# Moving the prompt's output products to steps 2, 4, 6 and 7 of the memory-attention loop, and the second tile's logits between the sample tile's output products

**Profiler page.** How to read it: one execution, slowest core, us unless ns; L and a number is a source line. 1 busy time by engine, 2 the same in 40 slices (tenths; PEclk the granted TensorE clock), 3 DMA queues, 4 the chain that set the end, 5 groups by cost and what they waited for, 6 DMA issues and landing times.

```text
span 1490.5 us, 21884 instructions
## 1 busy us (share of the span) xinstructions
PE 1442.8 (97%) x8238; PEld 715.5 (48%) x8239; DVE 555.4 (37%) x1257; ACT 306.9 (21%) x674; POOL 46.0 (3%) x58
## 2 busy tenths in 40 slices
PE   8999999999999989999999999999999999999996
PEld 6877777656886633333333333333333333333332
DVE  4266552013132473434334333333434334334234
ACT  1145654110013431111111111111111111111112
POOL 0010000330000000000000000000000000000000
PEclk9999999999999979999999999999999999999998
DMA  9423786832432589999999999999999999999994
GB/s 290 136 70 113 148 250 217 276 97 85 155 113 72 198 317 428 428 428 429 429 429 428 428 429 429 428 397 418 429 428 429 429 429 429 429 428 429 429 428 193
DMA packets 81998, 483.48 MB, mean 324 GB/s; under 512 B 16080, under 2 KB 45040, under 8 KB 55328
## 3 DMA queue, kind: packets, MB, share of 16 engines
q1 hardware_dynamic: 67760, 471.78, 77.9%
q0 software_dynamic: 3168, 9.11, 2.7%
q10 hardware_dynamic: 11024, 1.96, 0.8%
HBM read 475.16 MB, written 4.65 MB: 322 GB/s over the span
## 4 chain that ended last, share of the span: by engine, by line
PE 79%; DMA 18%; DVE 1%; ACT 1%; issue 1%; SPq 0%; DVEq 0%; ACTq 0%
PE bank L533 74%; DMA ring<-in_w_gu 16%; DMA ring<-in_cache_fox_k 1%; PE bank L1286 1%; PE bank L1206 1%; PE bank L701 1%; DMA ring<-in_w_in 1%; PE bank L1069 0%; PE bank L807 0%; PE bank L712 0%; PE bank L916 0%; PE bank L547 0%; DVE xr L2020 0%; PE bank L1139 0%; PE bank L1087 0%
## 5 line engine op out<-in xcount | busy, mean ns | idle before, releaser
L533 PE MATMUL bank<-ring,hT 128*64 128x512 f32 (+3 forms) x3648 | 807.9, 564 | 15.1 <-DMA ring<-in_w_gu 14.0
L533 PEld LDWEIGHTS bank<-ring,hT 128*64 128x64 f32 (+1 forms) x3648 | 302.6, 144 | 436.0 <-issue 387.4
L1978 DVE SCALAR_TENSOR_TENSOR xr<-bank,probTs,xr 128x512 f32<-128x512 f32 x198 | 139.3, 745 | 231.2 <-PE bank L533 231.2
L533 PE MATMUL bank<-hT,ring 128*128 128x384 f32 x384 | 124.7, 486 | 1.0 <-ACT ring L2230 1.0
L2015 DVE TENSOR_TENSOR mlaT<-bank,foxT 128x512 f32<-128x512 f32 x33 | 22.8, 692 | 224.5 <-ACT foxT L2384 224.5
L2378 ACT ACTIVATE probTs<-hT 128x512 f32<-128x512 f32 x33 | 20.8, 629 | 412.6 <-DVE hT L1997 412.6
L533 PEld LDWEIGHTS bank<-hT,ring 128*128 128x128 f32 x384 | 72.7, 190 | 50.9 <-issue 1.2
L533 PE MATMUL bank<-ring 128*128 128x256 f32 (+7 forms) x434 | 86.4, 399 | 2.0 <-DMA ring<-in_w_in 2.0
L533 PE MATMUL bank<-foxT 64*128 64x512 bf16 x600 | 82.1, 379 | 0.8 <-ACT foxT L2384 0.8
L533 PEld LDWEIGHTS bank<-ring 128*128 128x128 f32 (+3 forms) x434 | 61.7, 173 | 15.6 <-issue 5.3
L2384 ACT CAST foxT<-bank 128x512 bf16<-128x512 f32 x33 | 19.3, 586 | 215.7 <-PE bank L533 215.7
(11 more groups left out here) (336 smaller groups left out, 1260.9 us busy)
## 6 DMA issues: line engine op xcount, KB each, us to landing
ring<-in_w_gu SPq DMA_DIRECT2D x128, 2048.0 KB, 24.2
ring<-in_w_down SPq DMA_DIRECT2D x64, 2048.0 KB, 26.6
ring<-in_w_in SPq DMA_DIRECT2D x14, 1024.0 KB, 8.7
ring<-in_cache_fox_k SPq DMA_DIRECT2D x8, 1024.0 KB, 8.0
ring<-in_cache_fox_v SPq DMA_DIRECT2D x8, 1024.0 KB, 8.9
ring<-in_cache_mla_ckv SPq DMA_DIRECT2D x8, 512.0 KB, 4.8
ring<-in_w_out SPq DMA_DIRECT2D x4, 1024.0 KB, 5.2
ring<-in_cache_mem_k SPq DMA_DIRECT2D x8, 512.0 KB, 3.3
```

The source lines that it names most:

```text
L533: return pe.matmul(o, l, r, start=start, stop=stop, skip_group_check=True)
L1978: v.scalar_tensor_tensor(x, sums[i % 2][:, :], gate_e[:, i // 2, e], x, ALU.mult, ALU.add).then_inc(shares_added, 1)
```

**Starting point.**

| what | before |
|---|---|
| median time | 1490.24 us |
| profiled execution: its time, its span | 1492.38 us, 1490.5 us |
| TensorE busy | 1442.8 us, 97% |
| VectorE busy | 555.4 us, 37% |
| ScalarE busy | 306.9 us, 21% |
| chain that ended last | TensorE 79%, DMA 18% |
| DMA rate in nearly every slice from slice 16 of 40 on | 428 GB/s |
| load queue's wait for the routing table (L1360) | 13.7 us |
| loop's steps 2 to 9 on TensorE | 487.6 to 524.3 us |
| last two output products on TensorE | 524.56 to 534.64 us |
| first expert's products begin | 551.1 us |

**Task.**

```python
# T = 256 prompt tokens and 8 x 16 sample tokens: three tiles of 128 rows, D_MODEL 1024
def cross_attend(h, mk, mv, p):            # 4 heads of 128, 256 memory rows per sequence
    q = (h @ p['w_xq']).reshape(B, T, X_HEADS, X_HEAD_DIM)
    s = jnp.einsum('bthd,bmhd->bhtm', q, mk).astype(jnp.float32) * X_SCALE
    pr = jax.nn.softmax(s, axis=-1)
    o = jnp.einsum('bhtm,bmhd->bthd', pr.astype(mv.dtype), mv).reshape(B, T, X_WIDTH)
    return o @ p['w_xo']

def residual_tail(x, mix, mk, mv, p):
    x = x + mix
    x = x + cross_attend(rmsnorm(x, p['g_x']), mk, mv, p)
    h = rmsnorm(x, p['g_ffn'])
    return x + moe(h)      # logits = h @ w_router + b_router, top 4 of 32 experts, each
                           # a 1024 x 2048 and a 1024 x 1024 product in float32
```

**Patch.** On TensorE and VectorE the prompt's four output products and their additions go from steps 2, 3, 4, 5 to steps 2, 4, 6, 7. The second tile's transposes go from step 7 to step 9, with ScalarE's squares and the copies of that tile; its logits go from step 8 to between the sample tile's two output products. VectorE takes the second tile's logits and choice after the addition of the first of these products.

```diff
-        CROSS_AT = {2: (0, 0), 3: (0, 1), 4: (1, 0), 5: (1, 1)}
+        CROSS_AT = {2: (0, 0), 4: (0, 1), 6: (1, 0), 7: (1, 1)}
...
                 if b in CROSS_AT:
                     cross_out(*CROSS_AT[b])
-                if b in (6, 7):
-                    turn_x3(b - 6)
-                if b in (7, 8):
-                    logits(b - 7)
+                if b in (6, 9):
+                    turn_x3(b // 9)
+                if b == 7:
+                    logits(0)
                 if 1 <= b <= NB:
                     mem_values(b - 1)
             pe.wait_ge(free(("cO", NB - 1)), count(("cO", NB - 1)))
-            for j in range(2):
-                cross_out(2, j)
+            cross_out(2, 0)
+            logits(1)
+            cross_out(2, 1)
...
                 mem_part2(b)
                 if b in CROSS_AT:
                     cross_add(*CROSS_AT[b])
-                if b in (6, 7):
-                    half_out(b - 6)
+                if b == 6:
+                    half_out(0)
                 if b == 7:
                     logit_out(0)
-            logit_out(1)
+            half_out(1)
             n2 = 2 * NT + 2
             rms_rows(n2, 2, xr, x3n)
-            for t in range(2):
+
+            def scaled_choice(t):
                 link(v.scalar_tensor_tensor(logit[:, t, 0:NE], logit[:, t, 0:NE], rstd[:, n2 + t:n2 + t + 1], br_b, ALU.mult, ALU.add))
                 choose_four(t)
+
+            scaled_choice(0)
             for t in range(2):
                 high_part(t)
             cross_add(2, 0)
+            logit_out(1)
+            scaled_choice(1)
             for t in range(2):
                 low_part(t)
             cross_add(2, 1)
...
-                if b in (6, 7):
-                    cross_squares(b - 6)
-                    half_out(b - 6)
+                if b == 6:
+                    cross_squares(0)
+                    half_out(0)
+                if b == 9:
+                    cross_squares(1)
+                    half_out(1)
```

**Outcome.** About level: a run takes 0.26% more time than it did.

The changed kernel takes 1494.70 us (median of 8 runs, 1493.42 to 1496.54), the kernel before 1490.81 us in 8 runs beside it (1489.88 to 1492.07). The ratio is 1.0026, with a 95% interval of 1.0015 to 1.0036. That is 3.9 us more; forecast was 1.7 us more and a time of at most 1494.6.

The account below looks back on a forecast made before the run. Delay of the routing table was to delay the end about one for one, with VectorE as full as TensorE ahead of it. VectorE 0.2 plus clock about 1.5 gave +1.7 us: 1491.9 us, range 1489.2 to 1494.6.

Parts of the forecast that it names:

- the two steps without a product: Loop steps 3 and 5, which lose their output product: each should wait on ScalarE 0.63 us, about 1.3 us more.
- the clock's term: TensorE ahead of the third tile's turn and logits: lower clock after 4 us of idling, put at about +1.5 us.
- the other case: Clock falls near 521 us instead, so the second tile's logits come late to VectorE: about +1.5 us.
- the first case: Third tile's turn and logits, 3 us, may run at half speed after TensorE's idle time: +2.5 us.
- The term of 0.2 us for VectorE: VectorE's chain from the roots, now with the logit copy, ends its last addition as before to 0.2 us.

**Why the prediction was wrong.**

The main cause: between the loop and the routing table VectorE, not TensorE, sets the pace. The change let TensorE end its output products 3.5 us sooner, but VectorE's last output addition came 45.27 us after the start of step 2's product, as before (45.28). TensorE stood idle for 4.35 us, its granted clock fell to 0.50 (1.2 GHz), and the third tile's transposes and logits took 5.5 us instead of 3.0. By that the ranking, the small product from which the routing table is made, came 2.1 us later, and the last expert's transposes 2.2 us later. With four useless products put into that idle time the two took 3.0 us again, the ranking came as early as before the change, and the kernel took 1492.05 us instead of 1494.70. So the half clock stands for 2.1 us of the 3.9 us between the medians.

Right:

- That the two steps without a product would wait: 0.63 us each forecast, 0.52 measured.
- That TensorE would gain 3.5 us on the output products and lose it to VectorE: forecast an idle time of 4 us, measured 4.35. The roots were forecast behind the second tile's squares and 0.2 us later than before; the squares ended at 521.40 us and the roots began at 521.43, 0.2 us later from the start of step 2's product (33.51 against 33.27 us).
- That what delays the table delays the end about one for one: in the traces of the changed kernel and of five variants of it, the delay at the ranking and that at the last expert's transposes differ by less than 0.6 us.
- That the clock would fall in the idle time. The Trainium skill, TensorE: Matmul & The Clock Gate, in its part on the HAM clock gate, says that a gate sets the array's clock to one of two levels by how busy the array has lately been. The trace agrees: TensorE was idle from 529.63 us on, and the granted clock was 0.97 from 528 to 532 us and 0.50 from 532 to 540 us.

Wrong:

- The step that failed is the size of the clock's term in the sum "0.2 + about 1.5 = +1.7 us". The prediction had priced the half clock behind TensorE's idle time at 2.5 us and the other case, a fall of the clock near 521 us, at 1.5, and took a mean nearer the lower one. The case that came was the first, and it cost 2.1 us: the transposes and logits took 2.5 us longer, as priced, but VectorE's copy between them, for which TensorE had waited 0.44 us, no longer held it up. Taken by itself, the first case would have given 2.7 us and a better centre. The other case was seen in another order of the work: with VectorE's last addition put ahead of its splitting the clock fell at about 520 us, and VectorE's roots began 0.8 us later.
- The term of 0.2 us for VectorE did not arise at the last addition (45.27 against 45.28 us): the wait of 0.34 us that stood ahead of it before took it up.
- Nothing was put down for the end of the kernel. Measured from the start of step 2's product, the delay was 2.2 us at the last expert's transposes and 3.2 us at the span's end, where 0.9 us is a longer wait for the last output write (4.5 against 3.6 us). That wait was 4.5 us in all four traces of kernels with the second tile's logits between the sample products and 3.6 us in the three without, so in these seven traces it goes with that part of the change; its cause stays open. With the idle time filled it was still there, and the kernel was still slower than before, 1492.05 against 1490.78 us. The medians of the changed kernel and the one before differ by 3.9 us; the last 0.7 us is less than the spread from run to run, 2.2 us among the 8 runs of before, and is not explained.
- The range was built around 1490.24 us, the median of three runs. Eight runs gave 1490.81, and 27 later ones 1490.78, so 0.6 us of the miss is the base.

Both halves of the change bring a loss by the same mechanism. With the prompt's products put back into steps 2 to 5 and the second tile still late, the idle time and the half clock were unchanged and the time was 1493.81 us; the ranking was 0.9 us late instead of 2.1, since VectorE's chain began 1.2 us sooner without the two waits. With the products alone moved, TensorE idled 5.63 us, the ranking was 3.4 us late and the time was 1493.96 us. Of the latter I had expected 1492, because I counted on the low clock during the sample products. In the kernel before, the last two output products took 10.08 us where they take 7.2 at full clock, and that cost at most the 0.34 us that VectorE waited for the second, since it was busy until 534.33 us anyway. The beginning of that low stretch was not free: from 520.41 us on it had half of the second tile's logits in it, which took 1.92 us against 1.08 at full clock in the kernel with the products alone moved, and VectorE's roots stood behind them. By 532 us the clock was full again for the short chain of the third tile. In the changed kernel it was the other way round: full clock where TensorE was ahead, half clock where everybody waited for it. How much of that belongs to the order of the work and how much to the single execution is not shown, as each kernel has one trace; the half clock behind the idle time, though, came in all three that had over 4 us of it.

**What to carry to other kernels.**

Before taking work off TensorE, look at the engine that it meets next: if that engine's rows show no idle time up to the meeting point, the gain becomes idle time (4.35 us here), and a clock that falls in it can make the gain a loss just on the chain where every microsecond counts. A stretch at half clock costs little while another engine is the limit (at most 0.34 us here) and is dear in a serial chain (2.1 us), so ask of a reordering where it will put that stretch. The Trainium skill, Perfetto Trace Analysis, section Optimization Strategies, says to optimize the engines that block the critical path when TensorE waits for them; with VectorE's addition put ahead of the splitting, TensorE's idle time fell from 4.35 to 1.40 us here and the kernel took 1492.48 us, against 1494.70 with the change as it was and 1490.78 before it.

**What the runs showed of the hardware.**

- TensorE's clock can fall while the engine is nearly always busy. In the kernel before it was busy for 1.75 us of the 2 from 518 to 520 us and for all of the 6 us ahead, with logits, transposes and the products of the step, and the granted clock was at 0.57 from 520 to 522. What made it fall there was not tried.
- The same instructions can meet the fall or not. Up to step 8 the changed kernel and the one with the addition put first issue the same work; the second tile's transposes in step 9 took 1.04 us in the one trace and 1.85 us in the other. The Trainium skill, TensorE: Matmul & The Clock Gate, in its part on the HAM clock gate, calls the number of matmuls that run at the low clock run-variable, for one and the same kernel. These two traces go with that as far as the work ahead was the same; no kernel here was traced twice.
- Extra products can be worth their time: four of 0.9 us each, in a wait that was there anyway, gave back 2.1 us at the ranking.
- The wait for the last output write, 512 KB, took one of two lengths, the same in every kernel of a family: 3.6 us in the three kernels that keep the second tile's logits inside the loop, 4.5 us in the four that have them between the sample products.
